# Attention head outputs: multiplication by the inverse row sums moved from VectorE, once per query step, to GpSimd, once per head

## The edit

VectorE's `o_scale` goes. ScalarE's new `o_take` copies a step's output from PSUM to `oe` unscaled, ahead of the copy of the inverse rows, and these rows are kept for a whole head in a larger `rbc`, which lies where the rows of the sample tokens were. GpSimd's new `scale_head` multiplies the whole of `oe` (128x1024) by them once per head, and the store waits for that. In GpSimd's order the first key split of a pass comes ahead of the add for the pair before; one `scale_head` comes first in a pass, the other between the third and the fourth page. Semaphores are renamed and regrouped to match; the last pair keeps its old way, with its own small buffer `rbl`.

```diff
...
         khf = fa.put("khf", [P, TP], F32R)
         ncbf = fa.put("ncbf", [P, TP], F32)
         vacc = Area(PAGES_AT + 2080).put("vacc", [P, D], F32)
-        rbc = Area(SC_AT + PPB * NS * H * 4).put("rbc", [P, 2, 2 * P], F32)
+        rbc = Area(PAGES_AT - 3 * D * 4).put("rbc", [P, 2, TP], F32)
+        rbl = Area(SC_AT + PPB * NS * H * 4).put("rbl", [P, 2, 2 * P], F32)
 
 
         OS = 5
...
             def store_head(b, e):
 
                 apart(sp)
-                sp.wait_ge(at["odone"], PAIR * b + STEPS * (e + 1) + 2)
+                sp.wait_ge(at["oscaled"], 2 * b + e + 2)
                 sp.dma_start(o_t[bass.ds(b, 1), e * DH:(e + 1) * DH, :].rearrange("a p t -> (a p) t"),
                              oe[e][0:DH, :]).then_inc(oe_st[e], 16)
 
...
                 loaded = pool.to_reg(16 * 5 * (b + e)) if not isinstance(b, int) else 16 * 5 * (b + e)
                 apart(pool)
                 pool.wait_ge(qk_in[e], loaded)
-                pool.tensor_copy(kh[e][:, :], kd[e][:, :]).then_inc(at["khi"], 1)
-                pool.wait_ge(at["khi"], 2 * b + e + 1)
+                pool.tensor_copy(kh[e][:, :], kd[e][:, :]).then_inc(at["klo"], 1)
+                pool.wait_ge(at["klo"], 4 * b + 2 * e + 1)
                 pool.tensor_tensor(kl[e][:, :], kd[e][:, :], f32(kh[e][:, :]), ALU.subtract).then_inc(at["klo"], 1)
 
             def sample_values(b, g):
...
                 pool.wait_ge(sm["o"], added)
                 pool.tensor_tensor(vacc[:, :], vacc[:, :], vp[:, g % 2, :], ALU.add).then_inc(sm["o"], 1)
 
+            def scale_head(b, e):
+
+                spread = pool.to_reg(PAIR * b + STEPS * (e + 1)) if not isinstance(b, int) else PAIR * b + STEPS * (e + 1)
+                taken = pool.to_reg(PAIR * b + STEPS * (e + 1) + 2) if not isinstance(b, int) else PAIR * b + STEPS * (e + 1) + 2
+                apart(pool)
+                pool.wait_ge(at["rcopy"], spread)
+                pool.wait_ge(at["odone"], taken)
+                pool.tensor_tensor(oe[e][:, :], oe[e][:, :], rbc[:, e, :], ALU.mult).then_inc(at["oscaled"], 1)
+
             def add_halves(b, e):
 
                 pool.wait_ge(oe_st[e], 16 * (b + 1))
...
             pool.wait_ge(sm["pn"], 2)
             def head_pair(b):
 
+                if not isinstance(b, int):
+                    scale_head(b - 1, 1)
                 sample_values(b, 0)
+                k_split(b + 1, 0)
                 if not isinstance(b, int):
                     add_halves(b - 1, 1)
-                k_split(b + 1, 0)
-                for g in range(1, PPB):
+                for g in range(1, 3):
                     sample_values(b, g)
+                scale_head(b, 0)
+                sample_values(b, 3)
                 k_split(b + 1, 1)
                 add_halves(b, 0)
 
             head_pair(0)
             with pool.Fori(1, KB - 1) as b:
                 head_pair(b)
+            scale_head(KB - 2, 1)
             add_halves(KB - 2, 1)
             for g in range(PPB):
                 sample_values(KB - 1, g)
...
                 act.wait_ge(at["rfull"], s + 1)
 
                 act.wait_ge(at["odone"], s + 1)
-                act.activation(rbc[:, st % 2, :], ps[:, 6 + st % 2, 2 * P:4 * P], ACT.Copy).then_inc(at["rcopy"], 1)
+                e, j = st // STEPS % 2, st % STEPS
+                if isinstance(s, int) and s == 0:
+                    act.wait_ge(kv["s3dma"], 16 * 2)
+                    act.wait_ge(kv["rowdma"], 16)
+                elif j == 0:
+
+                    act.wait_ge(at["oscaled"], 2 * (b + st // PAIR) + e)
+                dst = rbl[:, st % 2, :] if isinstance(b, int) and b == KB - 1 else rbc[:, e, j * 2 * P:(j + 1) * 2 * P]
+                act.activation(dst, ps[:, 6 + st % 2, 2 * P:4 * P], ACT.Copy).then_inc(at["rcopy"], 1)
+
+            def o_take(b, st):
+
+                e, j = st // STEPS, st % STEPS
+                act.wait_ge(at["ofull"], PAIR * b + st + 1)
+                if j == 0:
+
+                    act.wait_ge(oe_add[e], 16 * (b + 1))
+                act.activation(oe[e][:, j * 2 * P:(j + 1) * 2 * P], ps[:, 6 + st % 2, 0:2 * P], ACT.Copy).then_inc(at["odone"], 1)
 
             def o_half(st):
 
...
                         pt_high(b, st, g)
                     if g == 0 and last and st >= 2:
                         o_half(st - 2)
+                    if g == 0 and st >= 2 and not last:
+                        o_take(b, st - 2)
                     if g == 0 and st >= 1:
                         r_copy(b, st - 1)
                     if g < 2 and not (last and st + 2 >= PAIR):
...
                                   f32(pth[st % 2][:, 4 * P * g:4 * P * g + turned(st, g)]),
                                   ALU.subtract).then_inc(at["ptlo"], 1)
 
-            def o_scale(b, st):
-
-                s = PAIR * b + st
-                e, j = st // STEPS, st % STEPS
-                spread = dve.to_reg(s + 1)
-                summed = dve.to_reg(s + 1)
-                stored_before = dve.to_reg(16 * (b + 1))
-                apart(dve)
-                if j == 0:
-                    dve.wait_ge(oe_add[e], stored_before)
-                dve.wait_ge(at["ofull"], summed)
-                dve.wait_ge(at["rcopy"], spread)
-                dve.tensor_tensor(oe[e][:, j * 2 * P:(j + 1) * 2 * P], ps[:, 6 + st % 2, 0:2 * P], rbc[:, st % 2, :],
-                                  ALU.mult).then_inc(at["odone"], 1)
-
             def o_sum(st):
                 e, j = st // STEPS % 2, st % STEPS
                 dve.wait_ge(at["ohalf"], st + 1)
...
                 dve.tensor_tensor(o, ps[0:DH, 6 + st % 2, 0:2 * P], otmp[:, st % 2, :], ALU.add).then_inc(at["osum"], 1)
                 dve.wait_ge(at["osum"], st + 1)
                 dve.wait_ge(at["rcopy"], PAIR * (KB - 1) + st + 1)
-                dve.tensor_tensor(o, o, rbc[e * DH:(e + 1) * DH, st % 2, :], ALU.mult).then_inc(at["odone"], 1)
+                dve.tensor_tensor(o, o, (rbl[:, st % 2, :] if st else rbc[:, 0, 0:2 * P])[e * DH:(e + 1) * DH, :], ALU.mult).then_inc(at["odone"], 1)
 
             def step(b, st, last=False):
 
...
                 for g in range(STEPS):
                     if g < width(st):
                         pt_low(b, st, g)
-                    if g == 0 and st >= 2 and not last:
-                        o_scale(b, st - 2)
                     if g == 2 and st >= 2 and last:
                         o_sum(st - 2)
                     if g in (1, 2) and not (last and st + 3 >= PAIR):
...
                 e, j = st // STEPS % 2, st % STEPS
 
                 if j == 0 and t == 0:
-                    pe.wait_ge(at["klo"], 2 * (b + st // PAIR) + e + 1)
+                    pe.wait_ge(at["klo"], 4 * (b + st // PAIR) + 2 * e + 2)
                     if first_head(b, st):
                         pe.wait_ge(qf_in, 16 * 3)
                     else:
```

More of the change, by code:

```diff
@@ L404, in build @@
         at = {k: sem(f"at_{k}") for k in
-              ("khi", "klo", "sfull", "sdr", "exp", "rinv", "rfull", "rcopy", "tfull", "pthi", "ptlo", "ofull", "ohalf", "osum", "odone")}
+              ("klo", "oscaled", "sfull", "sdr", "exp", "rinv", "rfull", "rcopy", "tfull", "pthi", "ptlo", "ofull", "ohalf", "osum", "odone")}
         oe_st = [sem(f"oe_st{e}") for e in range(2)]
@@ L980, in first_split @@
                 pool.wait_ge(sm["sc"], NS * PPB + PPB)
-                pool.tensor_copy(khf[:, :], kdf[:, :]).then_inc(at["khi"], 1)
-                pool.wait_ge(at["khi"], 1)
+                pool.tensor_copy(khf[:, :], kdf[:, :]).then_inc(at["klo"], 1)
+                pool.wait_ge(at["klo"], 1)
                 pool.tensor_tensor(klf[:, :], kdf[:, :], f32(khf[:, :]), ALU.subtract).then_inc(at["klo"], 1)
@@ L1549, in _ @@
         def _(dve):
-            for n, (s, credit) in enumerate(((ffn[0]["sum"], DBANKS), (ffn[0]["down"], 1), (at["ptlo"], 2), (at["odone"], 2),
+            for n, (s, credit) in enumerate(((at["oscaled"], 1), (ffn[0]["sum"], DBANKS), (ffn[0]["down"], 1), (at["ptlo"], 2), (at["odone"], 2),
                                              (kv["vt"], 2), (kv["vtok"], 2), (kv["vl"], 2),
```

## The computation

```python
def _attend(q, k, v, cum_q, cum_kT, q_pos):
    s = jnp.einsum("bqhd,bkhd->bhqk", q, k).astype(jnp.float32) * ATTN_SCALE
    s = s + jnp.swapaxes(cum_q, 1, 2)[..., None] - cum_kT[:, :, None, :]
    k_pos = jnp.arange(k.shape[1])
    s = jnp.where(k_pos[None, :] <= q_pos[:, None], s, -jnp.inf)
    p = jax.nn.softmax(s, axis=-1).astype(v.dtype)
    return jnp.einsum("bhqk,bkhd->bqhd", p, v)
```

## The kernel as it stood

| | |
|---|---|
| median of 3 runs | 2814.33 us (2813.22 to 2816.91) |
| the profiled execution's own time | 2815.04 us, span 2813.4 us |
| PE, DVE, ACT, POOL busy over the span | 94%, 42%, 28%, 30% |
| PE, DVE, ACT, POOL busy in 1703.0 to 1737.3 us, one pass of the pair loop | 33.06, 27.16, 25.06, 21.24 us of 34.30 |
| the same in 1668.6 to 1703.0 us | 31.67, 22.56, 21.60, 24.64 us of 34.40 |
| DMA wait of GpSimd's add of the second half, 6 passes | 27.5 us, longest 6.1 |
| its wait for the sample sum's copy, 6 passes | 32.3 us, longest 8.0 |

### One profiled run, no edit

The page is one execution under the profiler, slowest core; times in us unless marked ns, Lnnn a source line. Parts: engine busy times, 40 slices in busy tenths (PEclk is TensorE's granted clock), DMA queues, the critical chain, the costliest instruction groups (busy, mean ns, idle before and its releaser), DMA issues.

```text
span 2813.4 us, 44488 instructions
## 1 busy us (share of the span) xinstructions
PE 2633.8 (94%) x16651; PEld 2564.1 (91%) x16651; DVE 1168.8 (42%) x2280; ACT 797.7 (28%) x1491; POOL 840.6 (30%) x500
## 2 busy tenths in 40 slices
PE   8999979999999999878999899888899999999995
PEld 8999968999999999868999788778899999999984
DVE  2222374422222222575255677745532222222247
ACT  3111134111111111253222667632511111111114
POOL 2222244222222222243322666713522222222222
PEclk9999989999999999989999999989899999999996
DMA  3111111111111111104478877621111111111101
GB/s 115 45 45 45 45 32 38 46 46 47 51 47 46 46 46 45 32 23 143 152 263 295 254 209 207 191 72 46 31 46 46 46 46 52 46 46 46 46 31 61
DMA packets 203060, 225.92 MB, mean 80 GB/s; under 512 B 13223, under 2 KB 168871, under 8 KB 201884
## 3 DMA queue, kind: packets, MB, share of 16 engines
q1 hardware_dynamic: 194748, 190.40, 22.0%
q0 software_dynamic: 8160, 33.30, 3.7%
HBM read 182.43 MB, written 41.26 MB: 80 GB/s over the span
## 4 chain that ended last, share of the span: by engine, by line
PE 77%; DVE 10%; issue 4%; DMA 4%; ACT 2%; POOL 2%; SPq 1%; POOLq 0%; DVEq 0%; ACTq 0%
PE ps L2157 24%; PE ps L2158 24%; PE ps L2159 24%; DVE ln_d L1630 2%; DVE ln_t L1688 2%; DVE ln_t L1692 1%; PE ps L2498 1%; DMA o_t<-oe 1%; DMA ncb<-ccum 1%; DVE x L1793 1%; PE ps L2483 1%; PE ps L2480 1%; DVE ln_s L1638 1%; PE ps L2516 1%; ACT ln_y L1130 1%
## 5 line engine op out<-in xcount | busy, mean ns | idle before, releaser
L2157 PE MATMUL ps<-xh,whi 128*128 128x344 f32 x3264 | 1056.2, 324 | 50.5 <-issue 38.9
L2158 PE MATMUL ps<-xl,whi 128*128 128x344 f32 x3264 | 1049.5, 322 | 1.7 <-issue 1.7
L2159 PE MATMUL ps<-xh,wlo 128*128 128x344 f32 x3264 | 1048.7, 321 | 0.0
L765 POOL TENSOR_TENSOR wlo<-wraw,whi 128x1024 fp32r<-128x1024 f32 x196 | 468.3, 2394 | 1604.9 <-ACT whi L1049 1604.8
L2157 PEld LDWEIGHTS ps<-xh,whi 128*128 128x128 f32 x3264 | 619.0, 190 | 61.0 <-issue 44.1
L2158 PEld LDWEIGHTS ps<-xl,whi 128*128 128x128 f32 x3264 | 619.0, 190 | 2.8 <-issue 2.6
L2159 PEld LDWEIGHTS ps<-xh,wlo 128*128 128x128 f32 x3264 | 619.3, 190 | 0.0
L2157 PE MATMUL ps<-zh,whi 128*128 128x344 f32 x1440 | 474.5, 330 | 38.6 <-DVE x L1793 25.0
L1049 ACT ACTIVATE whi<-wraw 128x1024 fp32r<-128x1024 f32 x196 | 206.6, 1056 | 1061.5 <-DMA wraw<-ffn_w_gu 598.4
L2158 PE MATMUL ps<-zl,whi 128*128 128x344 f32 x1440 | 467.8, 325 | 0.0
L2159 PE MATMUL ps<-zh,wlo 128*128 128x344 f32 x1440 | 465.7, 323 | 0.0
(11 more groups left out here) (245 smaller groups left out, 2442.2 us busy)
## 6 DMA issues: line engine op xcount, KB each, us to landing
wraw<-ffn_w_gu SPq DMA_DIRECT2D x88, 512.0 KB, 3.8
wraw<-ffn_w_down SPq DMA_DIRECT2D x44, 512.0 KB, 3.6
kp<-cache_k SPq DMA_DIRECT2D x32, 512.0 KB, 5.9
vp<-cache_v SPq DMA_DIRECT2D x32, 512.0 KB, 5.3
wraw<-a_w_in SPq DMA_DIRECT2D x24, 512.0 KB, 3.7
q_t<-hl POOLq DMA_DIRECT2D x8, 1024.0 KB, 4.7
v_t<-vst POOLq DMA_DIRECT2D x8, 1024.0 KB, 7.6
vhl<-v_t SPq DMA_DIRECT2D x16, 512.0 KB, 6.4
```

The source lines that it names most:

```text
L765: pool.tensor_tensor(narrow(wlo[:, s, :], cols), narrow(wraw[:, s, :], cols), f32(narrow(whi[:, s, :], cols)), ALU.subtract).then_inc(w_lo, 1)
L2157: pe.matmul(out, w_h, m_h, start=start, stop=False)
L2158: pe.matmul(out, w_h, m_l, start=False, stop=False)
L2159: return pe.matmul(out, w_l, m_h, start=False, stop=stop)
```

## Measured

The kernel needs nearly the same time, 0.32% more.

The changed kernel took 2823.36 us in the median of 9 runs (2821.07 to 2832.42) against 2814.33 us for the kernel before: a ratio of 1.0032, with a 95% interval of [1.0019, 1.0045], or 9 us more. The forecast was 2811 us.

The account below looks back on a forecast made before the run. TensorE, busy about 96% of the pair loop, sets the pace, with GpSimd's round beside it; a net gain of about 0.5 us a pass, 7 x 0.5 = 3 us, gave 2811 us, between 2798 and 2824.

Parts of the forecast that it names:

- the list of what the change adds: Per pass: ScalarE eight copies of about 0.38 us, GpSimd two 128x1024 multiplications at 2.39 us; VectorE loses eight of 414 ns.
- The loop's sum: Pair loop: second key split starts 0.7 us later against its load, the load 1 to 2 us earlier; net 0.5 us a pass.
- the gain that it gave the new order: GpSimd's first key split ahead of the add: second page's sum and the load behind it come 1 to 2 us earlier.
- the slack of 1.7 us: GpSimd's second key split waited 1.68 us for its load; one 2.4 us multiplication ahead therefore delays it only 0.7 us.
- The path of that sum: TensorE may score the next pair only after GpSimd's second key split; it waited 3.2 us for it in six passes.
- idle time of ScalarE: ScalarE idled 42.5 us before 512-wide probability copies in six passes, 7 us a pass, absorbing most of the 3.0 us copies.
- VectorE's freed 3.3 us a pass: Eight 414 ns multiplications per pair leave VectorE; the prediction called this gain mostly idle time.
- the danger named in the forecast: Strongest way to the other side, in the pair loop: GpSimd's round becomes the pace and ScalarE's copy waits, giving 2825 us.
- both signs: Each second key split on GpSimd comes 1.2 us later; ScalarE's copy waits for the add's landing ahead of the row copies.
- The 1.5 us a pass named for it: Pair loop: later second key splits and ScalarE's wait for the add's landing cost about 1.5 us a pass together.

## Review

### Why the prediction was wrong

The forecast was 3 us less, by a gain of about 0.5 us in each of the seven passes of the pair loop; the kernel took 9 us more (ratio 1.0032).

**The main cause is a wait that the sum left out.** The larger buffer of inverse rows was put where the sample tokens' q, k and v rows lie, so ScalarE's first copy of inverse rows has to wait until the stores of these rows have landed: 6.89 us in the trace, at the start of the attention, with TensorE idle for 4.42 us of it at one stretch. With these two stores issued some 9 us earlier, and nothing else touched, the wait was 0.24 us and the ratio to the kernel before fell from 1.0032 to 1.0010: some 6.2 of the 9 us, give or take 5. The same wait put into the kernel before made that slower by 3.7 us (0.6 to 7.0). The failed step is the list of what the change adds: it took its operations, and not the buffer's new place, which the diff shows with the two added waits. The trace of before had the size. It is not SyncE that issues these stores, as it does the loads of the pair loop, but GpSimd, behind a key split; the last of them here (timeline; then the issue's row with its us to landing, counted from the issue's start):

```profile
1566.75 0.55 POOL L939 DMA_DIRECT2D k_sample<-stok  x1
```

```profile
k_sample<-stok POOLq DMA_DIRECT2D x1, 32.0 KB, 5.3
```

1566.75 + 5.3 is 1572.1 us, and the copy ran at 1565.46 us: 6.6 us too early. The Trainium skill, "DMA: Bandwidth & Descriptors", section "Rules for kernel authors", advises to issue a DMA early, compute, and wait on its semaphore late. The run with the earlier stores agrees: the same stores, issued ahead of a wait of GpSimd, cost ScalarE 0.24 us.

**The loop's sum failed as well, by the gain that it gave the new order.** With the wait at the start taken away the kernel still took 2.8 us more than the kernel before (-0.3 to 6.2), not 3 us less. The forecast set a better order on GpSimd (the first key split of a pass ahead of the add of a stored half), worth 1 to 2 us a pass, against two multiplications of 2.4 us a pass, put at 0.7 us by the slack of 1.7 us that one of them has against a load; that leaves 0.3 to 1.3 us a pass, and it took 0.5, so a gain of 1.2 us by the order. The new order alone, put into the kernel before, made it 4.8 us faster (1.7 to 7.6), 0.7 us a pass: less than the forecast had, since most of the wait only moved. GpSimd waited 33.5 us ahead of its adds before and 6.1 us with the order alone, but 9.8 and 32.6 us for the loads of its key splits. The multiplications, cut to an eighth of their columns in the kernel with the earlier stores, gave back 7.0 us (about 2 to 12; by the measured times, not seen in the one trace), 1.0 us a pass; the interval holds the 0.7 us. The net is 7.0 - 4.8 = 2.2 us more, and with the wait at the start 6.2 + 2.2 = 8.4 of the 9 us are accounted for, each of the three terms being uncertain by 3 to 5 us.

The path of that sum is not borne out either. It let GpSimd's gain reach TensorE through the wait for the second key split. But TensorE waited for the splits 4.4 us in the attention before, and 4.4 us with the order alone, which was 4.8 us faster. How a change in GpSimd's round reaches the time stays open.

**What held.** The moved output copies fit into idle time of ScalarE by the trace (383 ns each; its idle time before the 512-wide probability copies fell from 42.5 to 29.7 us), and no gain from VectorE's freed 3.3 us a pass shows: with the earlier stores and the multiplications cut to an eighth the changed kernel ran at a ratio of 0.9985, the kernel before with the new order alone, and no copies moved, at 0.9983. Some 5 us could still hide between the two. Of the danger named in the forecast, both signs are in the trace: the second key split, which waited 1.68 us for its load before, now follows GpSimd's own work without a gap, and ScalarE's copy waits for the add to land (5.3 us in four waits from 1600 to 1806 us). The 1.5 us a pass named for it do not show: a pass took 35.45 us for 35.17 us before, and it took 35.47 us in the kernel before with only the wait at the start added, whose loop is unchanged.

**What stays open.** Shortening the multiplication of one head of a pair alone gave about 2 us for either head, which the intervals of about 0.12% can't part from nothing or from half of the 7 us. With the first head's shortened the second key split had its slack against the load again, with the second head's it had not, and the ratio was 1.0003 for both: that the lost slack is the price of the multiplications is argued, not shown.

Of GpSimd as the place for such work the Trainium skill, "GPSIMD Engine Reference", section 4.1 "Engine selection", says that it is about 2 times slower than VectorE for elementwise operations of two inputs. Here the two can be set side by side: 2407 ns for 1024 columns on GpSimd, against 4 x 414 = 1656 ns in four pieces of 256 on VectorE, which also read PSUM: 1.45 times. For this case the measured figure holds.

### What to carry to other kernels

When a diff moves a buffer, look up who used that address last and when it is done with it: if a DMA reads it, the new writer inherits the landing of that DMA, and issue time plus landing against the writer's start gives the wait. A reorder inside one engine's round can be worth more than the offload that comes with it; try it alone (here it made the kernel 4.8 us faster, the whole change 9 us slower). When a wait is taken out by a reorder, look at which wait takes its place before the gain is put into a sum. And before a few tenths of a microsecond a pass are read from two traces, look at how far two executions of the same loop differ (here by 0.3 us a pass).

### What the runs showed of the hardware

The two stores of 32 KB from 8 partitions took 5.2 and 5.5 us to land in the changed kernel, where a store of the same size and shape some 165 us earlier had landed in 2.2 us. In the stretch of the wait the DMA engines were busy with other loads, and TensorE's clock stood at the lower of its two levels (1.2 and 2.4 GHz), a granted clock of 0.50. The row has the stretch, its length, the busy times of PE, PEld, DVE, ACT and POOL, the granted clock, the DMA engines' share and GB/s:

```profile
1571.00:1579.00 8.00, 2.69 (x12) 1.90 (x10) 0.69 (x1) 0.96 (x3) 2.54 (x3) 0.50 1.15 334
```

The wait did not bring the clock down: the granted clock was 0.50 from 1568 us on already, within a stretch from 1564.5 to 1570.0 us in which TensorE was idle, and it was 1.00 again from 1585 us, TensorE having been at work again since 1579.1 us. In the kernel before it was 0.50 from 1561 to 1570 us, after an idle stretch in the same place; so the low stretch was some 17 us long with the wait and 10 us without. What the load on the DMA engines adds to the landing was not tried.

On GpSimd a multiplication of 128x1024 float32 elements took 2.39 us with two full operands (`oe` by `rbc`), and 1.91 us where the second operand is one value repeated along each 64 columns (`vacc` from `vp` and `pst`), in the timeline of the changed kernel above.
